# First weight tile on ScalarE's DMA queue and two product blocks inside the prologue of a hybrid encoder step

## Chip, cores and metric

The kernel runs on one core of a Trainium2 chip. The metric is the device time of one execution in microseconds. The kernel before took 2630.98 us (median of three runs, 2627.73 to 2636.42).

## What is computed

One layer of a streaming hybrid encoder, for 1024 prompt rows and 8 x 16 sample rows, that is 1152 rows of 1024 float32 values, which share all weights. Cut to what matters here:

```
h = RMSNorm(x)
proj = h @ w_in            # [z | xBC | dt | q | k | v | gate_a | gate_b], 8208 columns
branch A: Mamba-2 scan on xBC, dt, gated by z        -> w_a
branch B: stick-breaking attention on q, k, v        -> w_b
x += (sigmoid(gate_a) * A + sigmoid(gate_b) * B) @ w_out
x += SwiGLU FFN;  x += per-layer embedding gate;  final RMSNorm
```

The change touches only the first line and the first few of the products of the second: the columns of k of the first pair of heads.

## The kernel before, in words

Every product keeps float32 accuracy by splitting both operands into a high part (fp32r) and the rest, and adding three matmuls: high x high, high x low, low x high. The activations stand transposed in SBUF as `R0_hi` and `R0_lo` (128 x 8 x 1152). A weight tile is 1024 rows x 128 columns of the weight matrix, fetched into `raw` (128 partitions x 8 runs of 512 B each, 512 KB), split by ScalarE into `w_hi` (`split_hi`, line 139) and by VectorE into `w_lo` (`split_lo`, line 148). There are two slots of each, used in turn. A product block is one tile against 384 rows: 8 k-steps x 3 matmuls of 128x384, 24 matmuls in all, into one of two PSUM banks `acc[0]`, `acc[1]`; three blocks make a tile.

`stage_prologue` is a block of its own, with a barrier behind it. There is one instruction list for each engine.

- SyncE issues the DMAs of rows 0 and 1 (128 x 1024 each, `rows_in`), of the gain broadcast to 128 partitions, of rows 2 to 8, of six small vector tables, then of weight tiles 0 and 1 (line 130), three tiny broadcasts, and tile 2, which waits until `split_lo` of tile 0 is done. All of them are on SyncE's DMA queue.
- ScalarE squares and sums each row tile as it lands (`square`, line 308), takes square roots by groups of row tiles (0 to 1, 2 to 4, 5 to 8; line 314), copies each transposed row tile out of PSUM as its high part (`high`, line 319), and splits tile 0 behind `high(6)` and tile 1 behind `high(8)`.
- VectorE turns the sums into factors (`factors`, lines 347 and 187 to 195), scales each row tile (line 361), and makes the low part of the row tile two back (`low`, line 355). Behind `low(7)` stands `split_lo` of tile 0, then `low(8)`, then a copy of the vector tables (line 369).
- TensorE transposes row tiles 0 to 8 (8 transposes of 128x128 each, line 387, into three PSUM tiles `pt` in turn), then runs product block 0 (`first_block`, matmuls on line 178) and the transpose of the vector tables (line 392).

`stage_pairs` follows. Its head is a list of nine product blocks, `PRE_BLOCKS` (k, v and q of the first pair; matmuls on line 709), of which block 0 has been done in the prologue. For block m ScalarE takes the accumulator out (lines 879, 888, 900), TensorE transposes the copied block (`pre_rows(m)`, line 728, behind product block m+1), and VectorE copies the transposed rows to `kv_out` (lines 1033 to 1038), from where SyncE stores them. Product block m waits until block m-2 has been taken out of its bank; `pre_rows(m)` waits until VectorE has drained the transposed rows of block m-2; the drain of block m-2 waits until the stores of block m-4, from the same buffer, have landed. SyncE's list here is: weight tile 3 (it waits for `split_lo` of tile 1, which VectorE does first after the barrier), 16 cache loads, the stores of k, the next weight tile, the stores of v. After that the loop over pairs of heads begins, and then all the other stages, none of which the change touches.

Of the kernel before, what the change touches and what calls it, by code (L numbers as in the profile page):

```python
# [38 lines left out]
KT = D // P  # L39
# [20 lines left out]
HEAD = 4  # L60
# [112 lines left out]
def first_product(S, pe, acc, slot, rb, k0, k1):  # L173

    hi, lo = [w[slot][:, :].rearrange("p (k c) -> p k c", k=KT) for w in (S.w_hi, S.w_lo)]
    for k in range(k0, k1):
        for n, (w, x) in enumerate(((hi, S.R0_hi), (hi, S.R0_lo), (lo, S.R0_hi))):
            last = pe.matmul(acc[:, 0:RBN], w[:, k, :], x[:, k, rb * RBN:(rb + 1) * RBN],
                             start=(k == 0 and n == 0), stop=(k == KT - 1 and n == 2))
    if k1 == KT:  # L180
        last.then_inc(S.acc_done, 1)


def inverse_root(dve, var, root, t, out, sem, base):


    dve.reciprocal(out, root).then_inc(sem, 1)
    dve.wait_ge(sem, base + 1)
    dve.tensor_tensor(t, var, out, ALU.mult).then_inc(sem, 1)
    dve.wait_ge(sem, base + 2)  # L190
    dve.tensor_tensor(t, t, out, ALU.mult).then_inc(sem, 1)
    dve.wait_ge(sem, base + 3)
    dve.tensor_scalar(t, t, -0.5, 1.5, ALU.mult, ALU.add).then_inc(sem, 1)
    dve.wait_ge(sem, base + 4)
    dve.tensor_tensor(out, out, t, ALU.mult).then_inc(sem, 1)
    dve.wait_ge(sem, base + 5)


def stage_prologue(nc, S, A, first_tiles):

    with ExitStack() as ctx:
# [25 lines left out]
        with nc.Block() as block:  # L227
            @block.sync
            def _(sp):
                def rows_in(r):  # L230
                    src = A.x_prompt[0, r * P:(r + 1) * P, :] if r < PT else A.x_sample.rearrange("b t d -> (b t) d")
                    sp.dma_start(x_rows[r][:, :], src).then_inc(x_in[r], 16)

                for r in range(2):
                    rows_in(r)
                sp.dma_start(gain[:, :], A.norm_mix_g[0:1, :].to_broadcast([P, D])).then_inc(gain_in, 16)
                for r in range(2, RT):
                    rows_in(r)
                table = [(A.norm_mix_g[0], V_MIX), (A.conv_b[0], V_CB), (A.mnorm_g[0], V_MN),
                         (A.norm_ffn_g[0], V_FFN), (A.norm_ple_g[0], V_PLE)]  # L240
                for v, at in table:
                    n = v.shape[0] // P
                    sp.dma_start(vec_rows[at:at + n, :], v.rearrange("(k p) -> k p", p=P)).then_inc(vec_in, 16)
                sp.dma_start(vec_rows[V_CW:V_CB, :],
                             A.conv_w[0].rearrange("t (c p) -> (t c) p", p=P)).then_inc(vec_in, 16)
                S.W.load(sp, 0, 2, 0, first_tiles[0])
                S.W.load(sp, 1, 2, 0, first_tiles[1])
                for v, dst in ((A.dt_bias, S.dt_bias), (A.a_log, S.a_log), (A.d_skip, S.d_heads)):
                    sp.dma_start(dst[:, :], v[0:1, :].to_broadcast([P, NH])).then_inc(par_in, 16)
                S.W.load(sp, 2, 2, 0, first_tiles[2])  # L250
# [46 lines left out]
            @block.scalar  # L297
            def _(act):
                act.nop().then_inc(S.hi_done, HEAD)
                act.nop().then_inc(S.acc_read_a, HEAD)  # L300
                act.nop().then_inc(S.kk_done, HEAD)
                act.nop().then_inc(S.gg_done, HEAD)
                act.nop().then_inc(S.o_read, HEAD)
                def square(r):
                    act.wait_ge(x_in[r], 16)
                    if r >= 1:
                        act.wait_ge(sq_done, r)
                    act.activation(x_sq[:, :], x_rows[r][:, :], ACT.Square,
                                   accum_out=mean_sq[:, r:r + 1]).then_inc(sq_done, 1)

                def roots(g):
                    cols = slice(*groups[g])
                    act.wait_ge(var_done, g + 1)
                    act.activation(root[:, cols], var[:, cols], ACT.Sqrt).then_inc(root_done, 1)

                def high(r):

                    act.wait_ge(x_t, r + 1)
                    act.activation(S.R0_hi[:, :, r * P:(r + 1) * P], pt[r % 3][:, :, :], ACT.Copy).then_inc(hi_ev, 1)

                square(0)
                square(1)
                roots(0)
                for r in range(2, 5):
                    square(r)
                roots(1)
                for r, later in enumerate(((5,), (6, 7), (8,))):
                    high(r)
                    for m in later:
                        square(m)  # L330
                roots(2)
                for r in range(3, RT):
                    high(r)
                    if r == 6:
                        S.W.split_hi(act, 0, 2, 0, HEAD)
                S.W.split_hi(act, 1, 2, 0, HEAD)

            @block.vector
            def _(dve):
                for s in (S.lo_done, S.acc_read_v, S.tp_drained, S.p_done, S.dve_steps.sem):  # L340
                    dve.nop().then_inc(s, HEAD)
                dve.wait_ge(gain_in, 16)
                def factors(g):
                    r0, r1 = groups[g]
                    cols = slice(r0, r1)
                    dve.wait_ge(sq_done, r1)
                    dve.tensor_scalar(var[:, cols], mean_sq[:, cols], 1.0 / D, EPS,
                                      ALU.mult, ALU.add).then_inc(var_done, 1)
                    dve.wait_ge(root_done, g + 1)
                    inverse_root(dve, var[:, cols], root[:, cols], newton[:, cols], rstd[:, cols], newton_done, 5 * g)  # L350

                def low(r):
                    dve.wait_ge(hi_ev, r + 1)
                    cols = slice(r * P, (r + 1) * P)
                    dve.tensor_tensor(S.R0_lo[:, :, cols], pt[r % 3][:, :, :],
                                      S.R0_hi[:, :, cols].bitcast(F32), ALU.subtract).then_inc(lo_ev, 1)

                for g, (r0, r1) in enumerate(groups):
                    factors(g)
                    for r in range(r0, r1):  # L360
                        dve.scalar_tensor_tensor(x_rows[r][:, :], x_rows[r][:, :], rstd[:, r:r + 1],
                                                 gain[:, :], ALU.mult, ALU.mult).then_inc(h_done, 1)
                        if r >= 2:
                            low(r - 2)
                low(RT - 2)
                S.W.split_lo(dve, 0, 2, 0, HEAD)
                low(RT - 1)
                dve.wait_ge(vec_t, 1)
                dve.tensor_copy(S.vec[:, :], pt[0][:, 0, 0:V_ALL])

            @block.tensor
            def _(pe):
                for s in (S.acc_done, S.z_done, S.tp_done, S.av_done):
                    pe.nop().then_inc(s, HEAD)
                pe.wait_ge(made, 2)

                def first_block(m, k0, k1):
                    pe.wait_ge(lo_ev, 3 * m + 3)
                    pe.wait_ge(S.lo_done, HEAD + 1)
                    first_product(S, pe, acc[m], 0, m, k0, k1)  # L380

                for r in range(RT):
                    pe.wait_ge(h_done, r + 1)
                    if r >= 3:
                        pe.wait_ge(lo_ev, r - 2)
                    for k in range(KT):
                        last = pe.transpose(pt[r % 3][:, k, :], x_rows[r][:, k * P:(k + 1) * P], S.ident[:, :])
                    last.then_inc(x_t, 1)
                first_block(0, 0, KT)
                pe.wait_ge(vec_in, 6 * 16)  # L390
                pe.wait_ge(lo_ev, RT - 2)
                pe.transpose(pt[0][:, 0, 0:V_ALL], vec_rows[:, :], S.ident[0:V_ALL, 0:V_ALL]).then_inc(vec_t, 1)

# [142 lines left out]
def stage_pairs(nc, S, A, b0, u0, tiles, next_tiles, fourth_tile):  # L538
# [4 lines left out]
    with ExitStack() as ctx:  # L543
# [157 lines left out]
        def tensor(pe):  # L701
# [145 lines left out]
                turn_rows(ev, None, pre_end(m), HEAD + m - 1)  # L847

            for m in range(PRE_BLOCKS):
                if m >= 1:  # L850
                    pe.wait_ge(S.lo_done, HEAD + u0 + m // 3 + 1)
                    pe.wait_ge(S.acc_read_a, HEAD + b0 + m - 1)
                    product(b0 + m, m // 3, m, 0, KT)
                if 1 <= m <= 6:
                    pre_rows(m - 1)
# [2498 lines left out]
```

## Time and profile before

| | |
|---|---|
| Median of the runs | 2630.98 us |
| The profiled execution: its own time | 2638.77 us |
| Its span, first to last instruction | 2637.0 us |
| Mean granted clock of TensorE | 0.982 |
| TensorE busy | 2564.6 us, 97% |
| VectorE, ScalarE, GpSimd busy | 61%, 36%, 13% |
| DMA, mean over the span | 95 GB/s |
| First product matmul of block 0, of block 1, of block 2 | 34.41, 41.26, 45.78 us |

How to read it: times in rows are microseconds from the start of the span. "PE" is TensorE's matmuls, "PEld" its weight loads, "DVE" VectorE, "ACT" ScalarE, "SPq" SyncE's queue of DMA issues. A row of the timeline gives start, duration, engine, line, operation, result and operands, and in brackets the idle time ahead of it and what ended it. The granted clock is a share of full speed: 1.00 is the level of 2.4 GHz and 0.50 that of 1.2 GHz.

### The profile page before, as it was taken

The page shows a single profiled execution, that of the slowest core. Times are in us where ns is not written, and L with a number is a line of the kernel's source. Part 1 is how long each engine was busy: PE and PEld are TensorE (multiplying, and loading weights), DVE is VectorE, ACT ScalarE, POOL GpSimd, SP SyncE. Part 2 cuts the span into 40 slices and gives each one's busy share as a digit, 9 for nine tenths or more (in the row PEclk, how much of TensorE's full clock was granted, in tenths as well). Part 3 has the DMA queues.
Part 4 walks back from the last instruction along what each step waited for, and adds up shares of the span by engine and source line. Part 5 has one row for each costly group of instructions (what it writes and reads, how often), then busy time and mean ns, then how long its engine had stood idle before and what let it go on. Part 6 is the DMA issues. An engine that isn't in the chain of part 4 may idle for free.

```text
span 2637.0 us, 49565 instructions
## 1 busy us (share of the span) xinstructions
PE 2564.6 (97%) x17637; PEld 2440.9 (93%) x17637; DVE 1604.4 (61%) x2589; ACT 954.3 (36%) x1797; POOL 334.0 (13%) x323
## 2 busy tenths in 40 slices
PE   7999999999999999999979999989999999999997
PEld 6888888888879999999979999989999999999997
DVE  4656765766675666566654451386556655776775
ACT  4443433433342545454452112342222222111333
POOL 0222222322231101010200002100000000000210
PEclk8999999999999999999979999999999999999999
DMA  6543443434433131313145434422222224222223
GB/s 138 96 111 77 101 103 82 108 85 106 84 77 62 37 97 35 100 34 87 49 160 193 166 118 133 138 81 71 75 75 75 75 75 166 95 100 76 76 62 113
DMA packets 341852, 249.72 MB, mean 95 GB/s; under 512 B 118868, under 2 KB 311208, under 8 KB 341672
## 3 DMA queue, kind: packets, MB, share of 16 engines
q1 hardware_dynamic: 341672, 247.37, 34.2%
q8 instruction: 107, 1.75, 0.3%
q14 instruction: 73, 0.60, 0.1%
HBM read 182.21 MB, written 65.10 MB: 94 GB/s over the span
## 4 chain that ended last, share of the span: by engine, by line
PE 87%; issue 5%; DVE 3%; ACT 2%; DMA 1%; POOL 0%; SPq 0%; DVEq 0%; POOLq 0%; ACTq 0%
PE banks L2417 18%; PE acc L709 16%; PE sacc L165 15%; PE bank L2806 10%; PE bank L165 7%; PE bank L2929 3%; PE o L802 3%; PE tp L788 3%; PE z L758 3%; PE tp L744 1%; PE bank L1922 1%; PE ys L1378 1%; PE ys L1383 1%; PE ys L1395 1%; PE o L813 1%
## 5 line engine op out<-in xcount | busy, mean ns | idle before, releaser
L1174 POOL TENSOR_TENSOR wgt<-wgt,left 128x128 f32<-128x128 f32 (+2 forms) x224 | 210.2, 944 | 579.3 <-DVE left L1121 411.2
L709 PE MATMUL acc<-operand_hi,w_hi 128*128 128x384 f32 x784 | 278.1, 355 | 0.8 <-PEq L227 0.8
L1121 DVE TENSOR_TENSOR_SCAN left<-keep,left 128x128 f32<-128x128 f32 (+2 forms) x224 | 241.6, 1091 | 43.4 <-ACT keep L957 41.1
L165 PE MATMUL sacc<-operand_hi,w_hi 128*128 128x384 f32 x768 | 267.1, 348 | 0.0
L709 PE MATMUL acc<-operand_hi,w_lo 128*128 128x384 f32 x784 | 264.2, 337 | 0.0
L709 PE MATMUL acc<-operand_lo,w_hi 128*128 128x384 f32 x784 | 263.5, 336 | 0.0
L165 PE MATMUL sacc<-operand_hi,w_lo 128*128 128x384 f32 x768 | 259.3, 338 | 0.0
L165 PE MATMUL sacc<-operand_lo,w_hi 128*128 128x384 f32 x768 | 259.3, 338 | 0.0
L139 ACT ACTIVATE w_hi<-w_raw 128x1024 fp32r<-128x1024 f32 x120 | 126.6, 1055 | 308.0 <-PE bank L2806 199.4
L148 DVE TENSOR_TENSOR w_lo<-w_raw,w_hi 128x1024 fp32r<-128x1024 f32 x120 | 148.8, 1240 | 119.7 <-ACT w_hi L139 118.7
L957 ACT ACTIVATE keep<-z 128x128 f32<-128x128 f32 (+2 forms) x224 | 108.9, 486 | 248.7 <-PE z L764 113.7
L165 PE MATMUL bank<-operand_hi,w_hi 128*128 128x384 f32 x528 | 179.1, 339 | 1.5 <-DVE w_lo L148 1.5
L2806 PE MATMUL bank<-d_act_hi,w_hi 128*128 128x384 f32 x528 | 177.1, 335 | 1.5 <-DVE d_x_t L2858 1.5
L2858 DVE TENSOR_TENSOR d_x_t<-d_x_t,bank 128x384 f32<-128x384 f32 x264 | 139.7, 551 | 61.9 <-PE bank L2806 61.8
L165 PE MATMUL bank<-operand_hi,w_lo 128*128 128x384 f32 x528 | 177.1, 335 | 0.0
L165 PE MATMUL bank<-operand_lo,w_hi 128*128 128x384 f32 x528 | 177.1, 335 | 0.0
L2806 PE MATMUL bank<-d_act_hi,w_lo 128*128 128x384 f32 x528 | 177.0, 335 | 0.0
L2806 PE MATMUL bank<-d_act_lo,w_hi 128*128 128x384 f32 x528 | 177.0, 335 | 0.0
L1056 DVE COPY w_t<-tp 128x128 f32<-128x128 f32 (+2 forms) x224 | 113.3, 541 | 97.8 <-PE tp L788 96.5
L709 PEld LDWEIGHTS acc<-operand_hi,w_hi 128*128 128x128 f32 x784 | 148.2, 189 | 12.1 <-issue 12.0
L2417 PE MATMUL banks<-operand_hi,u_ring_hi 128*128 128x288 f32 x528 | 156.0, 295 | 1.3 <-DVE u_c22a L2563 1.0
L2417 PE MATMUL banks<-operand_hi,u_ring_lo 128*128 128x288 f32 x528 | 156.2, 296 | 0.0
(406 smaller groups left out, 6410.9 us busy)
## 6 DMA issues: line engine op xcount, KB each, us to landing
w_raw<-in_w_in SPq DMA_DIRECT2D x65, 512.0 KB, 6.9
k_cache<-in_cache_k SPq DMA_DIRECT2D x256, 64.0 KB, 2.5
v_cache<-in_cache_v SPq DMA_DIRECT2D x64, 256.0 KB, 4.4
d_hid<-s_hidden SPq DMA_DIRECT2D x11, 1152.0 KB, 5.3
w_raw<-in_w_down SPq DMA_DIRECT2D x22, 512.0 KB, 3.6
w_raw<-in_w_gate SPq DMA_DIRECT2D x11, 512.0 KB, 4.1
w_raw<-in_w_up SPq DMA_DIRECT2D x11, 512.0 KB, 5.2
u_raw<-in_w_gate SPq DMA_DIRECT2D x11, 512.0 KB, 4.1
```

The source lines that it names most:

```text
L139: act.activation(hi, S.raw[u0 % 2][:, 0:cols], ACT.Copy).then_inc(S.hi_done, 1)
L148: dve.tensor_tensor(lo, S.raw[u0 % 2][:, 0:cols], hi.bitcast(F32), ALU.subtract).then_inc(S.lo_done, 1)
L165: last = pe.matmul(acc[:, 0:RBN], w[:, k, :], a[:, k, rows], start=(n == 0), stop=(n == 3 * kts - 1 and more is None))
L709: last = pe.matmul(a[:, 0:RBN], w[:, k, :], x[:, k, rows], start=(k == 0 and n == 0), stop=(k == KT - 1 and n == 2))
L758: last = pe.matmul(zb[h][:, 0:n], q[half, r * P:(r + 1) * P], k[t.par][half, s0:s0 + n], start=(m == 0), stop=(m == 2 and not cut))
L957: act.activation(keep[u % 2][:, 0:n], zb[u % 2][:, 0:n], ACT.Sigmoid, scale=-SB_SCALE)\
L1056: dve.tensor_copy(w_t[x % 4][:, 0:c, :], src[:, 0:c * P].rearrange("p (c m) -> p c m", c=c))\
L1121: dve.tensor_tensor_scan(rev(lf, c0, c1), rev(k, 0, n), rev(k, 0, n), lf[:, c1:c1 + 1], ALU.mult, ALU.bypass).then_inc(S.p_done, 1)
L1174: pool.tensor_tensor(w[:, 0:n], w[:, 0:n], left[left_of(u)][:, c0 + 1:c1 + 1], ALU.mult)\
L2417: last = pe.matmul(q[:, s, :], w[:, k, :], a[:, k, cols], start=first, stop=(k == KH - 1 and m == 2), skip_group_check=not fresh[n])
L2806: last = pe.matmul(a[:, 0:RBN], w[:, k, (d % 4) * P:(d % 4 + 1) * P], r[:, k, rb_cols(rb)], start=(k == 0 and m == 0), stop=(k == 1 and m ...
L2858: dve.tensor_tensor(x[:, d, rb_cols(rb)], x[:, d, rb_cols(rb)], acc[n % 3 if final and n >= 12 else n % 6][:, 0:RBN], ALU.add)\
```

## The change

- ScalarE issues the DMA of weight tile 0 on its own queue, ahead of its first `square`; SyncE no longer issues it.
- ScalarE splits tile 0 behind `high(3)` instead of `high(6)`.
- VectorE runs `split_lo` of tile 0 behind the scaling of row tile 6 and `low(4)`, instead of behind `low(7)`.
- TensorE runs product block 0 in three parts: k-steps 0 to 2 behind the transposes of row tile 7, k-steps 3 to 5 behind those of row tile 8, then k-steps 6 and 7. Behind the transpose of the vector tables it runs product block 1, all 24 matmuls, into `acc[1]`.
- In `stage_pairs` the product of block 1 falls away; `pre_rows(0)`, which stood behind it, is now the first thing that TensorE does there.

```diff
@@ SyncE, prologue
-                S.W.load(sp, 0, 2, 0, first_tiles[0])
                 S.W.load(sp, 1, 2, 0, first_tiles[1])
@@ ScalarE, prologue
                 act.nop().then_inc(S.o_read, HEAD)
+                S.W.load(act, 0, 2, 0, first_tiles[0])
+
                 def square(r):
@@
                 for r in range(3, RT):
                     high(r)
-                    if r == 6:
+                    if r == 3:
                         S.W.split_hi(act, 0, 2, 0, HEAD)
                 S.W.split_hi(act, 1, 2, 0, HEAD)
@@ VectorE, prologue
                         if r >= 2:
                             low(r - 2)
+                        if r == 6:
+                            S.W.split_lo(dve, 0, 2, 0, HEAD)
                 low(RT - 2)
-                S.W.split_lo(dve, 0, 2, 0, HEAD)
                 low(RT - 1)
@@ TensorE, prologue
                     last.then_inc(x_t, 1)
-                first_block(0, 0, KT)
+                    if r >= 7:
+                        first_block(0, 3 * (r - 7), 3 * (r - 6))
+                first_block(0, 6, KT)
                 pe.wait_ge(vec_in, 6 * 16)
                 pe.wait_ge(lo_ev, RT - 2)
                 pe.transpose(pt[0][:, 0, 0:V_ALL], vec_rows[:, :], S.ident[0:V_ALL, 0:V_ALL]).then_inc(vec_t, 1)
+                first_block(1, 0, KT)
@@ TensorE, stage_pairs
             for m in range(PRE_BLOCKS):
-                if m >= 1:
+                if m >= 2:
                     pe.wait_ge(S.lo_done, HEAD + u0 + m // 3 + 1)
```

## Rows read from the trace of the kernel before

**Rows 1.** The page: busy time of the engines, then the chain that ended last.
```profile
PE 2564.6 (97%) x17637; PEld 2440.9 (93%) x17637; DVE 1604.4 (61%) x2589; ACT 954.3 (36%) x1797; POOL 334.0 (13%) x323
...
PE 87%; issue 5%; DVE 3%; ACT 2%; DMA 1%; POOL 0%; SPq 0%; DVEq 0%; POOLq 0%; ACTq 0%
```
**Rows 2.** Timeline, ScalarE and VectorE: squares of rows 0 and 4, then factors.
```profile
4.38 1.06 ACT L308 ACTIVATE x_sq<-x_rows 128x1024 f32<-128x1024 f32 x1 [1.95 <-DMA x_rows<-in_x_prompt]
...
11.53 1.06 ACT L308 ACTIVATE x_sq<-x_rows 128x1024 f32<-128x1024 f32 x1
...
12.71 0.17 DVE L347 TENSOR_SCALAR mix_var<-mean_sq 128x3 f32<-128x3 f32 x1 [0.83 <-ACT x_sq L308]
```
**Rows 3.** DMAs of row tiles 3 and 4, then weight tile 0: issue, landing.
```profile
L232 SPq DMA_DIRECT2D x_rows<-in_x_prompt x2: 440/442/443, 2.7 to 3.2; - x2
DMA to landing us min/median/max: 7.5/7.9/8.3
...
L130 SPq DMA_DIRECT2D w_raw<-in_w_in x1: 588/588/588, 8.4 to 8.4; - x1
DMA to landing us min/median/max: 16.1/16.1/16.1
```
**Rows 4.** Stretches: engines busy, clock, DMA share, GB/s; rows, tile 2, a later tile.
```profile
2.30:16.30 14.00, 4.45 (x23) 4.09 (x24) 6.67 (x16) 10.75 (x19) 5.15 (x19) 1.00 0.97 379
...
34.50:45.00 10.50, 9.74 (x46) 9.48 (x47) 3.40 (x9) 0.89 (x3) 0.00 (x0) 0.84 0.89 59
...
203.00:205.00 2.00, 2.00 (x17) 1.83 (x13) 1.77 (x2) 0.68 (x2) 0.41 (x1) 1.00 0.83 173
205.00:207.00 2.00, 2.00 (x15) 1.97 (x14) 0.00 (x0) 0.16 (x1) 1.09 (x1) 1.00 0.62 156
```
**Rows 5.** Timeline, ScalarE and VectorE, 21 to 34 us.
```profile
21.45 1.92 ACT L319 ACTIVATE operand_hi<-x_t 128x1024 fp32r<-128x1024 f32 x2
...
26.13 1.22 DVE L355 TENSOR_TENSOR operand_lo<-x_t,operand_hi 128x1024 fp32r<-128x1024 f32 x1
27.27 1.28 DVE L361 SCALAR_TENSOR_TENSOR x_rows<-x_rows,mix_rstd,mix_gain 128x1024 f32<-128x1024 f32 x1
...
33.05 1.22 DVE L148 TENSOR_TENSOR w_lo<-w_raw,w_hi 128x1024 fp32r<-128x1024 f32 x1
```
**Rows 6.** Timeline, TensorE: transposes of row tile 7; block 0's first matmul.
```profile
28.60 1.97 PE L387 MATMUL x_t<-ident,x_rows 128*128 128x128 f32 x8 [0.36 <-DVE x_rows L361]
...
34.41 0.41 PE L178 MATMUL acc<-operand_hi,w_hi 128*128 128x384 f32 x1 [1.91 <-DVE w_lo L148]
```
**Rows 7.** Stretches again: TensorE's clock from 30 to 38 us.
```profile
30.00:32.00 2.00, 1.64 (x8) 1.25 (x7) 2.00 (x3) 1.27 (x2) 0.00 (x0) 0.51 0.00 0
32.00:34.00 2.00, 0.51 (x5) 0.27 (x3) 2.00 (x3) 1.46 (x2) 0.00 (x0) 1.00 0.00 0
...
36.00:38.00 2.00, 2.00 (x8) 2.00 (x7) 0.00 (x0) 0.00 (x0) 0.00 (x0) 0.50 0.98 56
```
**Rows 8.** Timeline, TensorE and ScalarE around the barrier and block 1.
```profile
40.24 0.26 PE L392 MATMUL x_t<-ident,vec_rows 112*128 112x112 f32 x1
...
41.48 0.49 ACT L888 ACTIVATE qkv_stage<-acc 128x384 f32<-128x384 f32 x1
...
45.78 0.42 PE L709 MATMUL acc<-operand_hi,w_hi 128*128 128x384 f32 x1
```
**Rows 9.** Chain in order of time, one product block; then a stretch of the loop.
```profile
46.03 4.20 PE acc L709 x24
...
116.00:196.00 80.00, 80.00 (x643) 70.92 (x643) 50.59 (x74) 31.73 (x78) 21.68 (x24) 1.00 0.45 107
```
**Rows 10.** Timeline behind the barrier: SyncE's issues, one drain, TensorE's fifth transposes.
```profile
43.08 12.92 SPq L628 DMA_DIRECT2D k_cache<-in_cache_k  x16
...
60.41 0.56 DVE L1038 COPY kv_out<-tp 128x384 f32<-128x384 f32 x1 [6.91 <-DMA out_new_k_prompt<-kv_out]
...
63.60 0.49 PE L728 MATMUL tp<-ident,qkv_stage 128*128 128x128 f32 x3
```

## Prediction

> **What bounds the kernel now.** I read the page first: TensorE is busy 97% of the span and carries 87% of the chain that ended last [rows 1]. So a microsecond counts only where it moves TensorE's first full stretch, and all work behind it, forward or back. Then the timeline of the first 46 us, to see who sets that start.
>
> Three links follow each other. First the DMA: row tile 4 is issued at 3.2 us and lands 8.3 later, at 11.5 [rows 3], and ScalarE squares it at 11.53 without a gap [rows 2]. VectorE's factors for tiles 2 to 4 wait for that square and start at 12.71 [rows 2]. The second link is VectorE: from there it alternates scalings and low parts with hardly a gap; `split_lo` of tile 0 comes at 33.05 [rows 5] and `low(8)` behind it ends near 35.4. Third is TensorE: block 0 waits for that split and starts at 34.41 [rows 6]; a block of 24 matmuls takes 4.20 us at full clock [rows 9], 0.174 each, but this one takes 5.8 (34.41 to 40.24), because the clock stood at the 1.2 GHz level in the middle of it [rows 7]. Then a barrier, block 1, and at 45.78 block 2 [rows 8]. The measure of the change is the start of block 2: 45.78 before.
>
> **Part by part: order on VectorE and TensorE.** `split_lo` goes in front of the scaling of row tile 7. It takes one place in a list that starts a new instruction every 1.14 (26.13 to 27.27, [rows 5]). Its inputs are there: `high(3)` and `high(4)` ran at 21.45 to 23.37, so `split_hi` of 1.05 us fits behind `high(3)`, ends at 23.5, pushes `high(4)` to 24.5, and `low(4)` needs that only at 26.13. So transposes 7 move from 28.60 to 29.74 and take 1.97 [rows 6], to 31.7. Part one of block 0 is 9 x 0.174 = 1.6 us, and with its fill ends at 33.4. Transposes 8, which could have run at 32.1, run then, 1.1 us at full clock (a little over half of the 1.97 at the low level), to 34.5. Parts two and three, 15 matmuls, end at 37.1, the table transpose and block 1 (4.2 + 0.2) at 41.6. VectorE's `low(8)` now follows `high(8)` at 35.5 and ends near 36.8, still ahead of TensorE. TensorE was last at the barrier before, at 40.50 [rows 8], and is so now: barrier +1.1.
>
> Behind the barrier a new wait appears. Block 2 needs `acc[0]`, which ScalarE takes out only after the barrier; before, block 1 hid that. The two copies end 1.47 us after TensorE's last end (40.50 to 41.97, [rows 8]). Queued behind this wait on TensorE are `pre_rows(0)` (some 0.25 us, three transposes) and block 2 with all that follows. So block 2 starts at 41.6 + 1.5 + 0.25 = 43.35 instead of 45.78: -2.4 us, with the clock full from 32 us on.
>
> **The clock.** It rose to the 2.4 GHz level at 32 us after transposes that kept TensorE 1.64 of 2 us busy, and stood at 1.2 GHz again from 36 to 38, after TensorE had been busy for 0.51 of the 2 us from 32 [rows 7]. The new order has no such hole, but opens one of 1.14 us in front of transposes 7, so the rise can come later. A matmul of 384 columns at 1.2 GHz takes 0.32 instead of 0.174 us. Ends: nothing, and 24 matmuls and transposes 8 all low, 24 x 0.147 + 0.9 = +4.4. The nearest row is the rise at 32.0, just where part one starts, so I take six slow matmuls, +0.9. Subtotal -1.5 (from -2.4 to +2.0).
>
> **Behind the barrier.** SyncE's chain (tile 3, then 16 cache loads in 12.92 us, then the stores, [rows 10]) starts with the barrier, so it is up to 1.1 us later while TensorE is 1.5 to 2.4 earlier. The drain of block 2's rows waits for stores and ends at 60.97; TensorE wants it at 63.60 [rows 10]. The slack is 2.6 us and the two shifts together are 2.6 to 3.5, so at most 0.9 of the gain is given back; at my subtotal (1.5 + 1.1) nothing is. Other drains have more slack. In the loop TensorE is busy for 80.00 of 80 us [rows 9], so what is left at block 2 reaches the end.
>
> **The tile on ScalarE's queue.** Its issue costs about the 0.588 us of SyncE's [rows 3] and is free: ScalarE waits 1.95 us for row 0 anyway, until 4.38 [rows 2]; without that cover it would cost the 0.6. On SyncE all that stands behind the removed issue (tile 1, the broadcasts) goes 0.6 earlier, and tile 2 some 5 us earlier since `split_lo` is; nobody waits for these.
>
> What does cost is the transfer. The 16 DMA engines are 0.97 busy with rows at 379 GB/s from 2.3 to 16.3 [rows 4]. The weight tile comes as 1024 runs of 512 B, 64 to each engine, and is now in flight with them. In front of row tile 4 each engine has 6 x 8 = 48 runs of 4 KB (rows 0 to 4 and the gain). If the engines take one from each queue in turn, 48 weight runs stand in front of row 4, and row 4 is on the path with no slack. The price of a run: no row has two queues at work, so I bound it. The lower end is nothing (the engine fits it in while it waits for memory). The upper end is 0.139 us: tile 2, nearly alone, moved at 59 GB/s and kept the engines 0.89 busy [rows 4]; 524 KB at 59 GB/s is 8.9 us for 64 runs. Between them stands a later tile of the same matrix: it kept the engines 0.83 and 0.62 busy for 2 us each [rows 4], 2.9 us, and with 0.6 allowed for its edges 0.055 for each of 64 runs. I take that one, since part of the 0.139 is waiting that other transfers can fill: 48 x 0.055 = +2.6, from 0 to +6.7. Rows 5 to 8 get at most 16 more weight runs in front of them, 0.9 us, and the squares in front of theirs have moved by 2.6 already. The gain gets 24 in front, 1.3 us, and its two scalings end before the new factors at 15.3.
>
> **Sum**: +2.6 - 1.5 = +1.1 us on the profiled execution of 2638.77, so 2639.9. That execution stood 7.8 above the median, so on the scale of the runs 2632.1.
>
> **Rivals.**
> 1. *Full price of sharing.* Each weight run holds its engine as long as it did alone: 48 x 0.139 = +6.7, net +5.2, 2636.2. For it: the busy share was about 1 in both kinds of transfer [rows 4], so there seems no spare time on an engine. Against: the same kind of tile needed less than half the engine time later. The Trainium skill (DMA: Bandwidth & Descriptors, Queues, rings and completion order) says that each DMA engine goes round the queues that have work, a packet at a time, and (Issuing engines are not separate DMA queues) that issuing from several engines saves only the issue time; by that rule this rival holds, and no run here has shown it yet.
> 2. *The whole tile goes first* (the slower side). The weight runs get through in front of row tile 4 altogether: 64 x 0.139 = 8.9, net +7.4, 2638.4. The place is the square of row 4 at 11.53, whose landing moves one to one. The change turns into a loss once the row's delay exceeds 1.5 us, and into one that can be measured from 9.4 us. For it: nothing gives rows precedence. Against: rows 0 and 1 are issued at the same time as the tile.
> 3. *No contention.* Row 4 lands at 11.5 as before. Then -1.5, or with the full clock -2.4 and up to 0.9 given back at the fifth transposes: 2629.3. For it: 59 GB/s is far from what the engines can move, so they wait for memory in such a transfer.
> 4. *The tile is starved*, so the early split does not do what it says. If rows keep precedence the tile lands at 16.75 + 8.9 = 25.7. `split_hi` then holds ScalarE from 22.5 to 25.7 and `high(4)` to 27.7, where `low(4)` wanted it at 26.13: +1.5, net 0, 2631.
>
> **How the numbers follow.** Forecast (partial price) 0.37, rival 1 0.22, rival 2 0.06, rival 3 0.25, rival 4 0.10. A measurement can tell 0.3%, or 7.9 us, from no change. Nothing in the sum reaches that on the fast side: the whole gain is at most 2.4. On the slow side rival 2 comes to its edge, and with the clock's +3.5 over my value rival 1 does (8.7). So faster 0.02, same 0.92, slower 0.06. The range goes from rival 3, less 2 for the spread of the medians (the three runs differ by 8.7 us), to rival 2: 2627 to 2638.
>
> **What would show it.** The row to look at first is the square of row tile 4: 11.5 before, 14.1 by the forecast, 18.2 by rival 1, 20 by rival 2. The distance from there to `split_lo` of tile 0 should be 27.3 - 11.5 = 15.8 (was 21.5); more means rival 4. Block 2's first matmul should be at 45.78 + 1.1 = 46.9, with a gap of about 1.5 us ahead of TensorE's first transposes behind the barrier, ended by ScalarE's copy. Granted clock: full from about 33 us plus the row's delay, with no second fall. It would be wrong altogether if TensorE were idle for more than a microsecond between 50 and 80 us, or if the loop over pairs took a different time.

## The result, and the profile after

The changed kernel took 2638.42 us (median of 20 runs, 2633.24 to 2645.27) against 2633.95 us of the kernel before in 20 runs. The ratio is 1.0019, with a 95% interval of 1.0012 to 1.0026: slower by 3.2 to 6.8 us. The forecast was +1.1.

The timeline of the changed kernel, in the order of the prediction's steps: squares of rows 1 to 4, the DMA issues, `split_lo` of tile 0, the transposes 7, the first matmul of block 0, the table transpose. (Lines behind the prologue's new ones have moved by one to five.)

```profile
1.20 0.47 ACTq L130 DMA_DIRECT2D w_raw<-in_w_in  x1
1.72 0.60 SPq L236 DMA_DIRECT2D mix_gain<-in_norm_mix_g  x1
2.37 11.32 SPq L232 DMA_DIRECT2D x_rows<-in_x_prompt  x6
...
10.87 1.06 ACT L309 ACTIVATE x_sq<-x_rows 128x1024 f32<-128x1024 f32 x1 [5.26 <-DMA x_rows<-in_x_prompt]
...
17.73 1.06 ACT L309 ACTIVATE x_sq<-x_rows 128x1024 f32<-128x1024 f32 x1 [0.91 <-DMA x_rows<-in_x_prompt]
...
20.28 1.06 ACT L309 ACTIVATE x_sq<-x_rows 128x1024 f32<-128x1024 f32 x1
...
36.02 1.21 DVE L148 TENSOR_TENSOR w_lo<-w_raw,w_hi 128x1024 fp32r<-128x1024 f32 x1
...
38.48 1.97 PE L389 MATMUL x_t<-ident,x_rows 128*128 128x128 f32 x8 [1.49 <-DVE x_rows L362]
...
40.10 0.67 PE L178 MATMUL acc<-operand_hi,w_hi 128*128 128x384 f32 x1
...
46.06 0.26 PE L396 MATMUL x_t<-ident,vec_rows 112*128 112x112 f32 x1
```

Against [rows 2]: row 4's square stands at 20.28 instead of 11.53, 8.75 us late. Row 1 is already 5 us late, and the six row issues of SyncE take 11.32 us where they took 3.0 (0.44 each, [rows 3]). Against [rows 6, 8]: block 0 starts at 40.10 instead of 34.41, the table transpose at 46.06 instead of 40.24. So the distance from row 4's square to the table transpose fell from 28.71 to 25.78: the new order works, and the rows' delay swallows it.

The stretches of the changed kernel (columns as in [rows 4]: five engines, clock, DMA share, GB/s):

```profile
4.00:6.00 2.00, 0.00 (x0) 0.00 (x0) 0.00 (x0) 1.15 (x2) 1.62 (x7) 1.00 1.03 68
6.00:8.00 2.00, 0.00 (x0) 0.00 (x0) 0.00 (x0) 0.00 (x0) 1.56 (x7) 1.00 1.00 159
8.00:10.00 2.00, 0.00 (x0) 0.00 (x0) 0.00 (x0) 0.00 (x0) 0.62 (x3) 1.00 1.03 194
10.00:12.00 2.00, 0.00 (x0) 0.00 (x0) 0.00 (x0) 1.13 (x2) 0.00 (x0) 1.00 1.02 101
12.00:14.00 2.00, 0.00 (x0) 0.00 (x0) 0.00 (x0) 1.30 (x2) 0.00 (x0) 1.00 1.02 120
```

The DMA engines are as busy as with rows alone [rows 4] and move a third as much: the busy share says nothing here, the GB/s do.

Then the barrier, and the wait that the prediction expected in front of TensorE's first transposes; block 2 behind it; and a second wait at the fifth transposes. First the waits of TensorE from 40 to 110 us (total, times, longest), then the timeline:

```profile
PE tp L733 <- ACT qkv_stage L893: 1.2, 1, 1.2
PE tp L733 <- ACT qkv_stage L905: 0.6, 1, 0.6
```
```profile
51.20 0.49 ACT L893 ACTIVATE qkv_stage<-acc 128x384 f32<-128x384 f32 x1
...
51.74 0.55 PE L733 MATMUL tp<-ident,qkv_stage 128*128 128x128 f32 x3 [1.23 <-ACT qkv_stage L893]
...
52.04 0.42 PE L714 MATMUL acc<-operand_hi,w_hi 128*128 128x384 f32 x1
...
69.96 0.56 DVE L1043 COPY kv_out<-tp 128x384 f32<-128x384 f32 x1 [10.21 <-DMA out_new_k_prompt<-kv_out]
```

Block 2 starts at 52.04 instead of 45.78 [rows 8], +6.26. The fifth transposes wait 0.64 us (the row gives ScalarE as the releaser, which had long been done; VectorE's drain at 69.96 to 70.52 had not, and the transposes start at 70.67). It is the give-back of [rows 10]. With it the fifth transposes are 7.07 us late (70.67 against 63.60 in [rows 10]).

What becomes of it later is read from first and last starts of one kind of TensorE instruction, by tile, in both kernels: first the scores of the loop over pairs and the transposes of the scan stage in the kernel before, then in the changed one.

```profile
L758 PE MATMUL z<-k_hi,q_hi x192: 318/468/792, 76.9 to 791.5; 64*128 64x512 f32 x96, 64*128 64x128 f32 x32, 64*128 64x256 f32 x32, 64*128 64x384 f32 x32
L1451 PE MATMUL stp<-ident,hist x16: 272/273/331, 825.0 to 1220.2; 128*128 128x128 f32 x16
```
```profile
L763 PE MATMUL z<-k_hi,q_hi x192: 318/468/793, 84.0 to 798.7; 64*128 64x512 f32 x96, 64*128 64x128 f32 x32, 64*128 64x256 f32 x32, 64*128 64x384 f32 x32
L1456 PE MATMUL stp<-ident,hist x16: 272/273/331, 832.1 to 1219.4; 128*128 128x128 f32 x16
```

The loop begins 7.1 us late (76.9, 84.0), ends 7.2 late (791.5, 798.7), and the next stage begins 7.1 late (825.0, 832.1): TensorE is the bound and nothing is caught up. But in the scan stage the two executions differ by 7.9 us the other way (395.2 against 387.3 from first to last). The kernel before shows a granted clock below full in three of its stretches of 20 us (0.91, 0.92 and 0.83). Two of them, and then the changed kernel's stretch at the first of these places (columns as in [rows 4]):

```profile
920.00:940.00 20.00, 20.00 (x137) 18.77 (x136) 11.19 (x31) 14.29 (x23) 1.38 (x1) 0.91 0.10 25
...
1060.00:1080.00 20.00, 20.00 (x122) 19.15 (x121) 11.26 (x23) 11.12 (x16) 0.00 (x0) 0.83 0.10 27
```
```profile
920.00:940.00 20.00, 20.00 (x140) 18.76 (x139) 13.91 (x38) 16.68 (x30) 2.64 (x1) 1.00 0.13 27
```

That is not the change. Over the 18 traces of this study this distance takes values from 387.2 to 396.7 whatever the edit, and the whole span cannot be used to compare two traces: by the spans the changed kernel (2635.0) would be faster than before (2637.0). The start of block 2 can be used for large shifts, and the runs' medians. For small ones it is no sure guide either: from there to the first transposes of the scan stage the 18 traces take between 777.2 and 781.7 us, 779.3 in the kernel before.

### The profile page after: what moved, and what is told of

It reads as the page before. It is cut to its first block, busy times and chain, and to the rows that moved or that the text cites. A ratio compares the mean times of both kernels' runs of the same rounds, so it can differ in the third digit from the quotient of the medians.

```text
span 2635.0 us, 49567 instructions
## 1 busy us (share of the span) xinstructions
PE 2553.8 (97%) x17637; PEld 2429.5 (92%) x17637; DVE 1602.6 (61%) x2589; ACT 954.1 (36%) x1797; POOL 333.9 (13%) x323
## 4 chain that ended last, share of the span: by engine, by line
PE 84%; issue 5%; DVE 3%; SPq 2%; DMA 2%; ACT 1%; POOL 0%; DVEq 0%; POOLq 0%; ACTq 0%
PE banks L2422 18%; PE sacc L165 15%; PE acc L714 14%; PE bank L2811 10%; PE bank L165 7%; PE bank L2934 3%; PE o L807 3%; PE tp L793 3%; PE z L763 3%; PE tp L749 1%; PE bank L1927 1%; PE ys L1383 1%; SPq L633 1%; PE ys L1388 1%; PE o L818 1%
```

## The experiments

The traces are compared by four marks: the square of row 4 (the first rows' delay), the landing of row 8 (issue plus time to landing, the delay of all rows), the start of the table transpose (end of the front work) and the start of block 2. A line without a ratio is one execution.

| kernel | tile 0 issued | row 4 squared | row 8 landed | table transpose | block 2 | ratio to before (95%) |
|---|---|---|---|---|---|---|
| before | SyncE, 8.4 | 11.53 | 16.8 | 40.24 | 45.78 | |
| changed | ScalarE, 1.2 | 20.28 | 25.5 | 46.06 | 52.04 | 1.0019 (1.0012 to 1.0026) |
| e1_queue_only | ScalarE, 1.2 | 19.66 | 25.0 | 48.41 | 53.94 | 1.0037 (1.0023 to 1.0051) |
| e2_order_only | SyncE, 8.4 | 11.54 | 16.8 | 38.03 | 44.0 | 1.0003 (0.9993 to 1.0013) |
| e3_order_split4 | SyncE, 8.5 | 11.43 | 16.6 | 37.21 | 43.2 | 0.9998 (0.9989 to 1.0007) |
| e4_act_late | ScalarE, 11.4 | 11.37 | 16.8 | 38.08 | 44.1 | 0.9999 (0.9988 to 1.0010) |
| m1_long_runs | ScalarE, 1.2 | 12.79 | 18.1 | 38.47 | 44.5 | |
| m2_near_pitch | ScalarE, 1.2 | 13.14 | 18.4 | 39.12 | 45.1 | |
| m3_one_queue | SyncE, 1.7 | 20.08 | 25.4 | 46.24 | 52.2 | |
| m4_act_mid | ScalarE, 5.7 | 11.87 | 19.4 | 36.12 | 42.1 | |
| e5_act_after_sq0 | ScalarE, 4.5 | 12.38 | 19.9 | 39.17 | 45.16 | |
| e6_one_block | SyncE, 8.8 | 12.27 | 17.6 | 39.34 | 44.84 | |
| e7_mid_one_block | ScalarE, 5.8 | 11.94 | 19.4 | 37.81 | 43.35 | 0.9995 (0.9983 to 1.0007) |
| e8_act_mid_timed | ScalarE, 5.7 | 12.40 | 20.0 | 36.59 | 42.59 | 0.9998 (0.9987 to 1.0009) |
| f1_act_at_2us6 | ScalarE, 2.6 | 13.34 | 21.8 | 37.59 | 43.59 | |
| f2_one_queue_after_row4 | SyncE, 3.7 | 11.47 | 25.5 | 43.82 | 49.81 | |
| f3_gain_after_row4 | ScalarE, 1.2 | 23.01 | 25.6 | 49.81 | 55.80 | |
| f4_mid_one_block_again | ScalarE, 5.7 | 12.08 | 19.8 | 39.07 | 44.61 | 0.9991 (0.9982 to 1.0000) |

**The two halves apart.** e1 moves the DMA alone, e2 the order alone.

```diff
# e1, on the kernel before
-                S.W.load(sp, 0, 2, 0, first_tiles[0])
+                S.W.load(act, 0, 2, 0, first_tiles[0])    # ScalarE, ahead of square(0)
# e2, on the changed kernel
-                S.W.load(act, 0, 2, 0, first_tiles[0])
+                S.W.load(sp, 0, 2, 0, first_tiles[0])     # where it was
```

> The kernel before with one edit: weight tile 0 goes on ScalarE's DMA queue ahead of its first square; the order on VectorE and TensorE stays. My theory: the loss is all in the transfer beside the rows, and the new order gives something back. Then the square of row tile 4 stands at 20.3 us as in the changed kernel (11.53 before, +8.75) and block 2 starts at 45.78 + 8.75 = 54.5, ratio to before 1.0033. Rival theory (the order costs, the queue does not): row 4 at 11.5, block 2 at 45.8, ratio 1.000.

> The changed kernel with one edit undone: weight tile 0 is back on SyncE's queue, behind the rows and the tables. My theory: row 4's square at 11.5 as before. The tile lands at 24.5, so its split behind high(3) holds ScalarE until then and low(4) comes 0.5 late (26.6 instead of 26.13); block 2 starts between 43.9 (clock full) and 44.8, that is 1.0 to 1.9 us before the 45.78 of before, ratio 0.9993 to 0.9996. Rival theory (the order itself costs): block 2 at 46 us or later, ratio above 1.

e1: row 4 8.1 us late, block 2 8.2 us late, ratio 1.0037. The loss is in the queue edit, as the theory said. e2: ScalarE waits for the tile,

```profile
24.70 1.06 ACT L139 ACTIVATE w_hi<-w_raw 128x1024 fp32r<-128x1024 f32 x1 [2.23 <-DMA w_raw<-in_w_in]
```

and block 2 starts 1.8 earlier than before; the timed ratio can't tell that from nothing. e3 puts the split behind `high(4)`:

```diff
-                    if r == 3:
+                    if r == 4:
                         S.W.split_hi(act, 0, 2, 0, HEAD)
```

> As e2_order_only, with the split of tile 0 on ScalarE behind high(4) instead of high(3), so that it waits for the landing at 24.5 where nothing is queued that is due before 25.95. My theory: block 2 at 43.4 (clock full from 32 us) to 44.3 (six slow matmuls), ratio 0.9991 to 0.9994, the best of this family. Of that up to 0.9 us goes again where TensorE's fifth transposes wait for the drain of block 2's rows. Rival theory: above 1.

It starts block 2 at 43.2, 2.6 earlier than before, where 43.4 to 44.3 was expected. Its interval holds both the expected ratio and no change. Of the 2.6 us, 1.1 is left at the first transposes of the scan stage (823.96 against 825.04).

**What the 8.75 us are.** Three kernels keep the early issue and change the transfer. m1 and m2 leave out part of the computation: their tile 0 holds other numbers, so their outputs are not the layer's.

```diff
# m1 (first edit) and m2 (second), in place of the tile's source
-                S.W.load(act, 0, 2, 0, first_tiles[0])
+                S.W.load(act, 0, 2, 0, A.w_out[0][0:P, :].rearrange("p (k c) -> p k c", k=1))
+                S.W.load(act, 0, 2, 0, wsrc(A.w_out[0], 0))
# m3: on SyncE, between row 1 and the gain
+                S.W.load(sp, 0, 2, 0, first_tiles[0])
```

> The changed kernel, but the DMA on ScalarE's queue fetches the first 128 rows of w_out, 512 KB in 128 runs of 4 KB, instead of 1024 runs of 512 B of w_in (tile 0 so holds other numbers; nothing else differs). If the price is per run, or lies in how w_in's runs are spread in memory: 8 runs more on each engine, about 1.3 us as between two row tiles; the square of row 4 at 12.8, block 2 at 44.7 to 45.5. If two queues at work cost as such: row 4 at 15 or later.

> The changed kernel, but the DMA on ScalarE's queue fetches columns 0 to 127 of w_out: 1024 runs of 512 B as before, with 4,096 B from one to the next instead of 32,832 B (tile 0 so holds other numbers). If the price of the tile is its number of runs: row 4's square at 20.3 as in the changed kernel. If it is where w_in's runs lie in memory: the tile takes the 2.5 us of engine time or so that such tiles take later (4.1 us from issue to landing), and row 4 stands at 14.

> The changed kernel with the DMA of weight tile 0 on SyncE's queue, between row 1 and the gain; one queue only. Theory A (price is engine time of 64 slow runs): row 1 lands at 5.7 as before, gain and rows 2 to 4 are 8.9 late, row 4's square at 20.4, as with two queues. Theory B (two queues hinder each other's issues): row 4 well before 20, at 14 to 16.

Long runs cost row 4 1.3 us, the same number of short runs that lie 4 KB apart 1.6 us, and the short runs of w_in, 32.8 KB apart, 8.75. So neither the bytes nor the number of runs nor the second queue alone makes the price; where the runs lie in HBM does. m2 changes the matrix together with the distance, so which of the two counts isn't separated. Nor is the place all: in the kernel before, tile 0 landed 7.7 us behind the last row (24.5, 16.8) and tile 1 of the same matrix 4.7 us behind tile 0 (29.2). The row-4 squares of m1, m2, m3:

```profile
12.79 1.06 ACT L309 ACTIVATE x_sq<-x_rows 128x1024 f32<-128x1024 f32 x1
```
```profile
13.14 1.06 ACT L309 ACTIVATE x_sq<-x_rows 128x1024 f32<-128x1024 f32 x1 [0.16 <-DMA x_rows<-in_x_prompt]
```
```profile
20.08 1.06 ACT L308 ACTIVATE x_sq<-x_rows 128x1024 f32<-128x1024 f32 x1
```

m3 gives the price without any sharing: 64 runs in line ahead of row 4 delay it by 8.55 us, 0.134 us each, close to the 0.139 that the prediction had as its upper end. The Trainium skill (DMA: Bandwidth & Descriptors, Latency and other measured facts) reports lower bandwidth where rows lie a large power of two apart, 2 MiB and more, and that at 4 MiB 192 B more don't cure it. Its smallest pitch, 512 KiB, still went at 207 GB/s. The rows of w_in are 32,768 + 64 B apart, outside what it measured, and no run here shows that the cause is the same.

**When it is issued.** e4, e5, m4 and f1 keep the tile on ScalarE's queue and issue it later.

```diff
# e4: behind square(4); e5: behind square(0); m4: behind square(1), all with the split behind high(4)
+                S.W.load(act, 0, 2, 0, first_tiles[0])
# f1: at its place, held by a wait for GpSimd's fifth step
+                act.wait_ge(made, 5)
                 S.W.load(act, 0, 2, 0, first_tiles[0])
```

> The changed kernel with the tile still on ScalarE's queue but issued behind the square of row tile 4 (about 12.8 us), when SyncE has issued all rows and five of ten 512 KB transfers are still on their way; the split stands behind high(4). Theory A (the runs of both queues compete on the 16 DMA engines): rows 5 to 8 are held up, row 8 lands at 21 (turn by turn) to 25.6 us (whole tile first) instead of 16.75, and the factors of the last group start at 22.5 to 27 instead of 21.15; block 2 at 45 to 50 us. Theory B (what stalled were SyncE's issues, 11.3 us for six instead of 3.0, because the path that turns an issue into runs was busy with the tile): rows 5 to 8 land as before, the square of row 8 at 19.1, block 2 at 43.4 to 44.3, ratio 0.9991 to 0.9994.

> The changed kernel with the tile on ScalarE's queue, issued behind the square of row 1 (about 5.8 us), when SyncE has just issued the last of its row tiles, and no other weight tile stands ahead of it; split behind high(4). Theory A (runs of both queues take turns on the engines): 32 row runs per engine are left ahead of row 4, so it lands up to 32 x 0.139 = 4.4 us late, at 15.9, and row 8 up to 8.9 late. Theory B (only issues made while the tile's runs are generated are held up): the rows land as before, row 4's square at 11.4 to 11.6, and block 2 at 43.2 to 44.3; the tables and tile 1 on SyncE's queue are late instead.

> As m4_act_mid, with the tile's DMA issued on ScalarE's queue one square earlier, at about 4.4 us, when SyncE has issued rows 0 to 5 and perhaps 6. Theory B (what is issued while the tile's slow runs are being handed out waits for them; what is issued before is hardly touched): row 4's square at 11.5 to 11.9, rows 7 and 8 late by up to 8.9 us, factors of the last group at 24 to 27 instead of 21.0, block 2 at 45 to 49. Theory A (both queues' runs take turns on the engines whenever issued): the picture of m4_act_mid, row 4 at 12 to 12.5, last factors at 21.5 to 22, block 2 near 42.5.

> The changed kernel, the tile's DMA on ScalarE's queue held back until GpSimd's fifth step, about 2.6 us, when SyncE has issued rows 0, 1, the gain, row 2 and perhaps 3. If what counts is whether the rows are queued ahead of the tile: rows 2 and 3 land nearly as before, row 4 is late by between 0.9 (as for an issue at 4.5 us) and 8.75 us, nearer the latter, 4 to 8. If the two queues take turns whenever the tile starts: row 4 late by about 1 to 2 us, and the 8.75 belongs to the very start alone.

e4 spoke for theory B: no row is late, row 8 lands at 16.8 as before. By the squares m4 nearly does too (row 4 0.34 late, row 8 0.8), and e5's row 8 is 1.05 late. But the squares of rows 5 to 8 stand behind other work of ScalarE, which hides most of the delay. The landings show it: row 8 lands 2.6 us late in m4, 3.1 in e5 and 5.0 in f1, and in m4 the delay grows from 0.4 at row 4 over 0.9 and 1.7 to 2.5 at row 7. So theory B is refuted: the two queues share the engines. The packets of e5 between 9 and 16 us, SyncE's queue (q1) and ScalarE's (q10), go one for one:

```profile
q1 hardware_dynamic: 537, 1.95, 72.9%
q10 hardware_dynamic: 543, 0.28, 29.7%
```

(packets, MB, share of the 16 engines' time; by it a weight run held its engine for about 0.061 us, 0.297 x 16 x 7 / 543.) For the square of row 4, the one on the path, sharing is cheap: it is late by 1.8, 0.85 and 0.34 us for an issue at 2.6, 4.5 and 5.7 (0.9 in e8 and 0.55 in f4; e6, with no tile beside its rows, is 0.74 late by itself, so all but the first are hardly beyond the spread). Of the issues on ScalarE's queue only those at 1.2 us cost the whole price. Block 2 of m4 and e5 missed what was expected, 42.1 ahead of 43.2 to 44.3 and 45.16 behind 42.5, by the clock: transposes 8 and the matmuls in front of them ran at full clock in m4 and at the low level in e5.

The DMA issues of f1 and its square of row 4:

```profile
2.20 3.36 SPq L232 DMA_DIRECT2D x_rows<-in_x_prompt  x6
2.62 0.48 ACTq L130 DMA_DIRECT2D w_raw<-in_w_in  x1
...
13.34 1.06 ACT L310 ACTIVATE x_sq<-x_rows 128x1024 f32<-128x1024 f32 x1 [0.94 <-DMA x_rows<-in_x_prompt]
```

The row issues take 3.36 us there, not 11.3. Between 6 and 16 us e5 moves 327 GB/s at a DMA share of 1.01, the changed kernel between 4 and 14 us 129 GB/s at 1.02:

```profile
6.00:16.00 10.00, 3.65 (x16) 3.27 (x16) 5.46 (x15) 8.05 (x15) 2.15 (x9) 1.00 1.01 327
```
```profile
4.00:14.00 10.00, 0.00 (x0) 0.00 (x0) 0.00 (x0) 3.58 (x5) 3.80 (x15) 1.00 1.02 129
```

f2 and f3 ask what makes the difference.

```diff
# f2: SyncE's queue, between row 4 and row 5
+                    if r == 5:
+                        S.W.load(sp, 0, 2, 0, first_tiles[0])
# f3: the gain broadcast behind row 4, tile on ScalarE's queue at 1.2 us
```

> The changed kernel with the tile on SyncE's queue between row 4 and row 5. In one queue runs go in order, so rows 0 to 4 land as before (square of row 4 at 11.5), and rows 5 to 8 each 8.7 to 8.9 late: square of row 8 at about 26.6 to 27 instead of 19.06, factors of the last group at 27.9, block 2 at about 49.5. With the tile on its own queue from 4.5 us the same row came only 1.0 late; if the second queue is what makes the slow runs overlap with the rows, these two differ by 6 us or more. If the overlap comes from the backlog alone, row 8 here is at 20 to 22 too.

> The changed kernel (tile on ScalarE's queue at 1.2 us) with the gain's broadcast issued behind row 4. If the broadcast is what the tile collides with: rows 2 to 4 land soon behind row 1, row 4's square at 14 to 16, and the gain comes last of them. If it is not: what stands second behind row 1 now waits in the gain's place, row 2 at about 16 and row 4 at 18.5 to 19, the gain at 20.3; block 2 at 51 to 52 as before the move.

f2: in one queue the tile stands in line, as the square of row 5 in its timeline shows:

```profile
21.51 1.06 ACT L309 ACTIVATE x_sq<-x_rows 128x1024 f32<-128x1024 f32 x1 [7.54 <-DMA x_rows<-in_x_prompt]
```

Row 5 is squared 7.6 late (13.92 in the kernel before), row 8's square is at 26.66 and block 2 at 49.81, as expected. Row 8 lands at 25.5; with the same tile from its own queue at 4.5 us (e5) it lands at 19.9. So a second queue does let the pieces of w_in overlap with rows.

f3 does not show what its mark seems to say. The squares of rows 2 to 4 wait there for the gain, not for their rows: VectorE's first factors need it, ScalarE's root needs those, and the squares follow the root.

```profile
20.23 0.17 DVE L350 TENSOR_SCALAR mix_var<-mean_sq 128x2 f32<-128x2 f32 x1 [20.23 <-DMA mix_gain<-in_norm_mix_g]
20.43 0.20 ACT L317 ACTIVATE mix_root<-mix_var 128x2 f32<-128x2 f32 x1 [2.87 <-DVE mix_var L350]
20.55 1.04 ACT L311 ACTIVATE x_sq<-x_rows 128x1024 f32<-128x1024 f32 x1
```

By the landings row 2 is there at 16.4, row 4 at 18.9 (issued at 4.73, 14.2 to landing) and the gain at 20.2, just as expected for the case that the tile does not collide with the gain. What missed is block 2, 55.80 instead of 51 to 52: the expectation left out that the program needs the gain first.

What stays open is why an issue at 1.2 us is not shared like a later one. There the queues do not go one for one. In the changed kernel between 4 and 10.8 us, while row 1 and the gain are issued and not landed, ScalarE's queue moves five packets for each of SyncE's:

```profile
q10 hardware_dynamic: 734, 0.38, 82.7%
q1 hardware_dynamic: 149, 0.54, 20.0%
```

Such a weight run held its engine for about 0.123 us (0.827 x 16 x 6.8 / 734), twice as long as in e5. In every kernel with the full price (changed, e1, m3, f3, and f2 for rows 5 to 8) SyncE's issues behind the tile also stall: six take 10.3 to 11.3 us in changed, e1 and m3. They don't with the runs of w_out at the same time (3.5 in m1, 2.9 in m2), nor in f1 and e5, where the tile is issued among them, nor in m4, where it comes behind them. What sets the split and what holds the issues is not in the traces.

**One block or two.** e6 takes block 1 out of the prologue again, e7 does so on m4's order; e8 and f4 are the timed copies of m4 and e7.

```diff
-                first_block(1, 0, KT)
@@ stage_pairs
-                if m >= 2:
+                if m >= 1:
```

> e3_order_split4 without product block 1 in the prologue: it stands in stage_pairs again, behind the barrier. If moving block 1 helps, block 2 starts later than the 43.2 of e3_order_split4. My theory: it does not help, because block 1 behind the barrier hides ScalarE's two copies of block 0 (1.5 us), which the barrier otherwise puts on TensorE's path; with TensorE's last end at 37.5, block 1 starts at 38.2 and block 2 at 42.8, 0.4 earlier than in e3_order_split4.

> m4_act_mid again, timed: two blocks in the prologue. Block 2 at 42.1, 3.7 us earlier than before, up to 1.5 of it given back. Ratio 0.9986 to 0.9992, and not faster than e7_mid_one_block.

> The candidate: tile 0 on ScalarE's queue behind the square of row 1 (as m4_act_mid), split behind high(4), block 0 in three parts in the prologue, block 1 behind the barrier. Block 2 at 41.6 to 41.8 instead of 45.78, that is 4.1 us earlier; up to 1.5 of it goes again at the fifth transposes and in the first turn of the loop. Ratio to before 0.9985 to 0.9990. If by that the kernel is no faster (above 0.9995), the gain is lost in the loop over pairs.

> e7_mid_one_block once more, to narrow its interval (0.9983 to 1.0007). By its trace the end of the stage of pairs comes 4.6 us earlier than in the kernel before, so the ratio should lie at 0.9983 to 0.9995.

e6 missed its 42.8 (44.84): its rows were 0.8 late and its clock low longer. e7 missed its 41.6 to 41.8 (43.35), e8 its 42.1 (42.59), and both ratios lie above those expected (0.9985 to 0.9990, 0.9986 to 0.9992), which only their intervals still reach. The distance from the table transpose to block 2 is free of the rows' delay and of the clock. It is 5.98 us with block 1 in the prologue (changed, e3, m4) and 5.50 to 5.54 with it behind the barrier (before, e6, e7, f4). So moving block 1 costs 0.45 us, and it also brings the wait at the fifth transposes (0.3 to 0.8 us in e2, e3, e4, m4; none in e6 and e7). e7 and f4 are the best versions: 0.9995 and 0.9991, the upper ends of their intervals at 1.0007 and 1.0000. A gain of 0.1% is likely and not proven.

## Why the prediction was wrong, by its own steps

- **The step that failed is the tile's term in front of row 4**, 48 x 0.055 = +2.6 in the sum; it measured +8.75. The term assumed an overlap, run by run in turns with the rows, at a price that such company makes cheap. In the changed kernel there were no such turns (five weight runs to one row run), row 4 waited for all 64 runs, and each cost about what it costs alone: 64 x 0.134 = 8.6, by m3's price. Tile 2, read early in the kernel [rows 4], had said 0.139. That is rival 2, which had 0.06 of the chance, with its 8.9. Its effect on time, "net +7.4", measured +7.1 at the fifth transposes.
- **Turn-taking** (rival 1, and with it the rule of the Trainium skill, DMA: Bandwidth & Descriptors, Queues, rings and completion order, that each engine goes round its queues a packet at a time) holds run for run when the tile is issued at 4.5 us (e5), and there the price was nearer the forecast's 0.055 than rival 1's 0.139: 0.061 us a run in e5. For the issue that the change makes, one for one does not hold. A packet of that page can hold several runs, so five to one need not contradict the rule; it doesn't say why the split changes with the time of issue.
- **The new order.** VectorE's and TensorE's steps came as worked out: `split_lo` 15.74 behind row 4's square (36.02 - 20.28; forecast 15.8), transposes 7 at 18.2 behind it (forecast 18.2), TensorE last at the barrier. Forecast for the order -1.5; measured 6.26 - 8.75 = -2.5.
- **The clock.** It was low for six matmuls of part one, as I had taken, and there was no second fall. I still had 0.7 us too much; transposes 7, for one, hold TensorE for 1.6 us (38.48 to 40.10) and not 1.97. This term is luck: the distance from row 4's square to the table transpose is 24.2 us in m4, e8 and f1, 25.8 in e3, e7 and changed, 26.7 to 27.1 in e4, e5, e6 and f4, with nearly the same order of work. In e8 the transposes 7 took 1.09 us at full clock.
- **The new wait behind the barrier** was right: 1.2 us of idle, block 2 5.98 behind the table transpose. What I did not draw from it is that block 1 is better left where it was.
- **The give-back** at the fifth transposes was priced at 0 to 0.9, and at nothing in the sum; it was 0.64.
- **"What is left at block 2 reaches the end"** holds for the loss (7.1 us at 825), not for small gains: e4's block 2 is 1.7 us earlier than before, and its scan stage starts 0.7 later (825.8, 825.04).
- **ScalarE's issue** is free (0.47 us; row 0 is awaited until 4.46). Nobody waits for tiles 1 and 2.
- **The time.** Forecast +1.1, measured +4.5 in the medians, 3.2 to 6.8 by the interval of the ratio. The trace says +7.1 at 825 us, just beyond that interval. e1, with +7.9 there, measured +6.1 to +13.4. Whether some of the 7.1 is regained later or the difference is chance in the clock of the scan stage, these runs don't settle. My range ended at 2638, 0.4 below the median; it was built from the price 8.9 but left no room for the kernel before to stand 3 us above its first three runs. (Rival 3's 2629.3 should be 2629.5, 2630.98 - 1.5; nothing hangs on it.)

## What to carry to other kernels

Price a transfer by what the same transfer did under the same conditions (place in memory, time in the program), not by its bytes or the kindest row; a DMA share of 1 with a third of the GB/s is the sign of pieces that are slow to fetch. A slow strided load belongs behind the issues of the transfers that the first work waits for, and best on another queue: issued among or behind the rows it moved the square of row 4 by under 2 us and the landing of row 8 by at most 5, ahead of them or in line with them it cost about 8.7. And read a delay at the landing: the first instruction that uses the data may have waited for something else, as in f3, or have hidden the delay, as in m4. Before moving work across a barrier, ask what it hid behind the barrier.

## What the runs showed that was not expected

- The same 512 KB in 1024 runs of 512 B took row 4 1.6 us at a distance of 4,096 B (in w_out) and 8.55 to 8.75 us at 32,832 B (in w_in).
- SyncE's DMA issues, 0.44 us each, took 1.9 each when the strided tile was issued before the first of them.
- Two queues of plain loads shared the engines one packet for one in e5 and five for one in the changed kernel, and a 512 B run held its engine for 0.061 and 0.123 us there.
- Executions of nearly one order of work differ by up to 2.9 us in the first 40 us (24.2 to 27.1) and up to 9.5 us in the scan stage (387.2 to 396.7, at a mean granted clock of 1.00 and 0.97), about as much as the largest edit here is worth.
